# A diffusion step on eight cores: the filter ahead of the norm in the first stage, and the last modulation tiles loaded by GpSimd

## The diff under test

In the first stage the loads are issued in another order: half of w3 and the first decay tile ahead of x, x in two halves with a decay tile between. The tables of the first five units are issued by GpSimd once the second tile of x is in. The filter network and the four pairs of order 0 come ahead of the norm on every engine; the squares of x and their sums stand among them, the sums of the three column blocks side by side in one bank. The rows of 1/rms are made behind the first unit. The sixteen modulation tiles are multiplied four at a time behind units 0 to 3, one of each column block, all into one bank, and are turned behind unit 4; the norm starts one unit later. The tiles lie in four places that are used once and a ring of six: SyncE loads the first ten, GpSimd the last six (`late_mod`), each once the tile six before it has been multiplied, in GpSimd's own order of work. The diff, cut to its core (the places in memory, the second half of the sums of squares and the turn's operands are left out):

```diff
-    Q = 4
-    MOD_TILES, MOD_FREE, MOD_SLOTS = 16, 7, 12
+    MOD_TILES, MOD_ONCE, MOD_RING = 16, 4, 6
+    MODS_OF = [range(4 * m, 4 * m + 4) for m in range(4)]
+    MOD_TURN = 4
+    NORM_AT = 5
...
+        def mod_slot(n):
+            return n if n < MOD_ONCE else MOD_ONCE + (n - MOD_ONCE) % MOD_RING
+
+        def mod_load(n):
+            return n // 4 if n < MOD_ONCE + MOD_RING else n // 4 + 1
+
+        def mod_tile(n):
+            return n % 4, n // 4
...
         def _(sp):
             def load_mod(n):
-                if n >= MOD_SLOTS:
-                    sp.wait_ge(mod_mm, n - MOD_SLOTS + 1)
-                elif n == MOD_FREE:
+                if n == 0:
                     sp.wait_ge(net_mm, 2)
-                elif n == MOD_FREE + 1:
+                elif n == 1:
                     sp.wait_ge(net_h, 4)
-                elif n == MOD_FREE + 3:
-                    sp.wait_ge(w3_sum, 2)
-                sp.dma_start(ws[n % MOD_SLOTS][:], g.d["w_mod1"][n]).then_inc(mod_in[n % MOD_SLOTS], 16)
+                elif n == MOD_ONCE:
+                    sp.wait_ge(sq_mm, 5)
+                elif n == MOD_ONCE + 4:
+                    sp.wait_ge(sq_mm, KD)
+                q, kk = mod_tile(n)
+                sp.dma_start(ws[mod_slot(n)][:], g.d["w_mod1"][q * (MOD_TILES // 4) + kk]).then_inc(mod_in[mod_load(n)], 16)
+
+            def load_w3(o):
+                sp.dma_start(w3_raw[:, :, o], g.d["filt_w3"][:, :, o]).then_inc(w3_in[o], 16)
+
+            def load_decay(p):
+                sp.dma_start(decay[:, 2 * p:2 * p + 2], g.d["decay"][:, 2 * p:2 * p + 2]).then_inc(decay_in[p], 16)
+
+            def load_x(k):
+                sp.dma_start(x[k][:], g.d["xT"][k]).then_inc(x_in[k], 16)
 
             for dst, src in ((emb, g.d["emb"]), (w1, g.d["filt_w1"]), (vec, g.d["filt_vec"]), (w2, g.d["filt_w2"])):
                 sp.dma_start(dst[:], src).then_inc(net_in, 16)
+            load_w3(0)
             for dst, src in ((cond, g.d["cond_cols"]), (lam, g.d["lam"])):
                 sp.dma_start(dst[:], src).then_inc(cond_in, 16)
-            for k in range(KD):
-                sp.dma_start(x[k][:], g.d["xT"][k]).then_inc(x_in[k], 16)
-            sp.dma_start(w3_raw[:], g.d["filt_w3"]).then_inc(w3_in, 16)
-            for p in range(PAIRS):
-                sp.dma_start(decay[:, 2 * p:2 * p + 2], g.d["decay"][:, 2 * p:2 * p + 2]).then_inc(decay_in[p], 16)
+            load_decay(0)
             sp.dma_start(bias[:], g.d["hy_bias"]).then_inc(bias_in, 16)
-            for n in range(MOD_FREE):
+            for k in range(4):
+                load_x(k)
+            load_decay(1)
+            for k in range(4, KD):
+                load_x(k)
+            load_decay(2)
+            load_decay(3)
+            load_w3(1)
+            for n in range(MOD_ONCE):
                 load_mod(n)
             sp.dma_start(g.silu[:], g.d["cond_rows"]).then_inc(rows_in, 16)
             sp.dma_start(wf[:], g.d["wf"]).then_inc(wf_in, 16)
+            for n in range(MOD_ONCE, MOD_ONCE + MOD_RING):
+                load_mod(n)
...
-            for n in range(MOD_FREE, MOD_SLOTS):
-                load_mod(n)
             for dst, src in zip(g.consts, (g.d["conv"], g.d["mask_own"], g.d["q_cos"], g.d["q_sin"])):
                 sp.dma_start(dst[:], src).then_inc(g.const_in, 16)
-            for n in range(MOD_SLOTS, MOD_TILES):
-                load_mod(n)
...
+            def late_mod(n):
+                q, kk = mod_tile(n)
+                pool.dma_start(ws[mod_slot(n)][:], g.d["w_mod1"][q * (MOD_TILES // 4) + kk]).then_inc(mod_in[mod_load(n)], 16)
+
...
-            pool.wait_ge(w3_in, 16)
+            pool.wait_ge(x_in[1], 16)
             for m in range(TAB_SLOTS):
                 load_table(m)
             for s in range(PAIRS):
...
                 if m < ODD_UNITS:
                     fold_back(PAIRS + m)
                 next_table(m)
-            pool.wait_ge(made_const, 3)
+                if m < len(MODS_OF):
+                    for n in MODS_OF[m]:
+                        if MOD_ONCE <= n < MOD_TILES - MOD_RING:
+                            pool.wait_ge(mod_mm, n + 1)
+                            late_mod(n + MOD_RING)
+            pool.wait_ge(made_const, 2)
...
             def square_sum(k):
 
                 pe.wait_ge(squared, k + 1)
-                rows_ = slice(32 * (k % Q), 32 * (k % Q) + 32)
                 for i, (at, m) in enumerate(ROW_BANKS):
-                    mm = pe.matmul(late_bank[i][rows_, 0:m], g.ones[:, 0:32], sq[k][:, at:at + m], start=k < Q, stop=k >= Q)
+                    mm = pe.matmul(sum_bank[32 * i:32 * i + 32, 0:m], g.ones[:, 0:32], sq[k][:, at:at + m], start=k == 0,
+                                   stop=k == KD - 1)
                 mm.then_inc(sq_mm, 1)
...
-                    mm = pe.matmul(bank[n // 4][:, at % 512:at % 512 + m], rt[0:m, n:n + 1].to_broadcast([m, P]),
+                    mm = pe.matmul(late_bank[n // 4][:, at % 512:at % 512 + m], rt[0:m, n:n + 1].to_broadcast([m, P]),
                                    g.ident[0:m, 0:m], start=True, stop=True)
                     if n % 4 == 3 or n == len(TILES) - 1:
                         mm.then_inc(rows_mm, 1)
 
-            def mod_unit(n):
-
-                q, kk = divmod(n, MOD_TILES // 4)
-                if n == 0:
+            def mod_units(some):
+
+                if 0 in some:
                     pe.wait_ge(silu_cols, 1)
-                if kk == 0 and q < NB:
-                    pe.wait_ge(rows_out, q + 1)
-                pe.wait_ge(mod_in[n % MOD_SLOTS], 16 * (n // MOD_SLOTS + 1))
+                for load in sorted({mod_load(n) for n in some}):
+                    pe.wait_ge(mod_in[load], 16 * sum(mod_load(n) == load for n in some))
                 for i in range(2):
-                    k = 2 * kk + i
-                    rows_ = slice(32 * (k % Q), 32 * (k % Q) + 32)
-                    mm = pe.matmul(mod_bank(q)[rows_, 0:512], silu[:, k:k + 1].to_broadcast([P, 32]), ws[n % MOD_SLOTS][:, i],
-                                   start=k < Q, stop=k >= Q)
-                mm.then_inc(mod_mm, 1)
+                    for n in some:
+                        q, kk = mod_tile(n)
+                        k = 2 * kk + i
+                        mm = pe.matmul(sum_bank[32 * q:32 * q + 32, 0:512], silu[:, k:k + 1].to_broadcast([P, 32]),
+                                       ws[mod_slot(n)][:, i], start=k == 0, stop=k == KD - 1)
+                        if i:
+                            mm.then_inc(mod_mm, 1)
...
-                if o == 0 and hp < 2:
+                if hp == 0:
                     pe.wait_ge(w3_sum, 1)
+                    pe.wait_ge(net_h, 3)
+                elif hp == PAIRS:
+                    pe.wait_ge(net_h, 4)
                 elif hp == 2 * PAIRS:
                     pe.wait_ge(w3_sum, 2)
+                    pe.wait_ge(rows_out, len(ROW_BANKS))
...
-                        pe.wait_ge(mod_out, n + 1)
+                        pe.wait_ge(var, 1)
...
             pe.matmul(bank[2][:, 0:4 * HD], g.ones[0:1, :], lam[:], start=True, stop=True).then_inc(lam_mm, 1)
-            for k in range(3):
-                square_sum(k)
             for i in range(len(NET)):
                 layer(1, i)
-            for k in range(3, KD):
-                square_sum(k)
-            token_sum()
-            half_taps(0)
-            half_taps(1)
-            pe.wait_ge(net_pre, 2 * len(NET))
-            pe.wait_ge(done, 2)
-            rows()
-            for hp in range(2, 2 * PAIRS):
+            for hp in range(2 * PAIRS):
                 half_taps(hp)
-                for n in range(2):
-                    mod_unit(2 * (hp - 2) + n)
+                if hp == 1:
+                    for k in range(4):
+                        square_sum(k)
+                elif hp == 3:
+                    for k in range(4, KD):
+                        square_sum(k)
+                elif hp == 5:
+                    token_sum()
             for m in range(2 * M):
                 unit(m)
+                if m == 0:
+                    rows()
+                if m < len(MODS_OF):
+                    mod_units(MODS_OF[m])
+                elif m == MOD_TURN:
+                    mod_turn()
                 if m < ODD_UNITS:
                     for i in range(2):
                         half_taps(2 * (PAIRS + m) + i)
-                if m == 0:
-                    for n in range(12, MOD_TILES):
-                        mod_unit(n)
-                elif m == 1:
-                    mod_turn()
                 k = m - (2 * M - KD // 2)
...
-            square(0)
             for i in range(2):
                 sine(0, i)
-                square(1 + i)
-            for i in range(2):
-                pre(1, i)
-            square(3)
-            square(4)
-            for i in range(2):
-                sine(1, i)
-                square(5 + i)
-            square(7)
+            pre(1, 0)
```

(179 more changed lines are left out.)

## What the kernel has to compute

```python
mod = jax.nn.silu(c) @ w_ada + b_ada              # (6 * 1024); shift1, scale1 are its first 2,048
h = _rmsnorm(x, norm1_g) * (1.0 + scale1) + shift1
...
h = jnp.sin(fr * (emb @ w1 + b1))                 # filter network, L = 1024 times
h = jnp.sin(fr * (h @ w2 + b2))
h = (h @ w3).reshape(L, 2, HYENA_ORDER, D_HYENA)  # taps, two orders, forward and backward
h = h * jnp.exp(-t * jnp.abs(deltas))[:, None, None, :]
fwd, bwd = h[:, 0], h[:, 1]
two_sided = jnp.concatenate([fwd[:1] + bwd[:1], fwd[1:], zeros, bwd[1:][::-1]], axis=0)
hf = jnp.fft.rfft(two_sided, axis=0)
```

## Baseline

| what | value |
|---|---|
| median of 3 runs | 995.6 us (993.83 to 1001.64) |
| the profiled execution | 989.69 us, span of its slowest core 987.9 us |
| spans of the eight cores | 974.4 to 987.9 us |
| TensorE (PE) busy | 902.5 us, 91% of the span |
| VectorE, ScalarE, GpSimd busy | 639.1, 358.7, 115.2 us |
| data moved | 180.19 MB, mean 182 GB/s |

### One profiled run, no edit

One profiled execution on the slowest core, in us unless ns is written; L12 is line 12 of the kernel. 1 busy time (PEld: TensorE's weight loads), 2 busy tenths in 40 slices (PEclk: granted clock), 3 DMA queues, 4 the chain that ended last, 5 costly groups with the idle time before them and its releaser, 6 DMA issues. The chain is left out here.

```text
span 987.9 us, 13487 instructions; the slowest of 8 cores (974.4 to 987.9 us)
## 1 busy us (share of the span) xinstructions
PE 902.5 (91%) x5170; PEld 746.9 (76%) x5170; DVE 639.1 (65%) x976; ACT 358.7 (36%) x577; POOL 115.2 (12%) x156
## 2 busy tenths in 40 slices
PE   6889989997899998999999997999979987999996
PEld 2324437886888887888888876878768986999995
DVE  4678837777665256756666566776775268799652
ACT  5411433543445033324242334211111046677540
POOL 0335300111000000000000000241142000000000
PEclk9989999999899999999999978999999998999998
DMA  7962744797644643234332353896496786587720
GB/s 242 320 216 89 227 180 129 245 269 204 209 146 145 225 129 97 81 87 122 91 97 71 85 171 101 282 299 193 137 321 236 258 292 226 172 267 256 269 84 29
DMA packets 57783, 180.19 MB, mean 182 GB/s; under 512 B 8374, under 2 KB 13976, under 8 KB 57208
## 3 DMA queue, kind: packets, MB, share of 16 engines
q1 hardware_dynamic: 42904, 125.21, 40.0%
q0 software_dynamic: 14816, 54.12, 17.8%
HBM read 156.74 MB, written 17.67 MB: 177 GB/s over the span
## 5 line engine op out<-in xcount | busy, mean ns | idle before, releaser
L143 DVE TENSOR_TENSOR sequence_wlo<-sequence_raw,sequence_whi 128x1024 fp32r<-128x1024 f32 x52 | 62.9, 1218 | 49.9 <-ACT sequence_whi L138 49.9
L2153 DVE TENSOR_TENSOR tl_wlo<-hy_raw,tl_whi 128x1024 fp32r<-128x1024 f32 x72 | 86.7, 1219 | 7.0 <-ACT tl_whi L2100 7.0
L138 ACT ACTIVATE sequence_whi<-sequence_raw 128x1024 fp32r<-128x1024 f32 x52 | 54.7, 1058 | 85.3 <-PE own_u L104 36.3
L2100 ACT ACTIVATE tl_whi<-hy_raw 128x1024 fp32r<-128x1024 f32 x72 | 75.3, 1051 | 23.9 <-PE weights_b L113 15.9
L457 PE MATMUL st_b<-st_fold,st_tab 128*128 128x512 f32 x136 | 66.0, 638 | 8.6 <-DVE st_ob L681 4.9
L102 PE MATMUL at_proj<-sequence_whi,sequence_hhi 128*128 128x256 f32 x224 | 65.8, 294 | 4.3 <-DVE at_v L1495 4.3
L1462 DVE TENSOR_REDUCE at_nmax<-at_s 86x1 f32<-86x1280 f32 x32 | 46.1, 1480 | 30.6 <-PE at_s L1313 30.6
L1409 ACT ACTIVATE at_e<-at_s,at_nmax 86x1280 f32<-86x1280 f32 x32 | 42.3, 1322 | 59.2 <-DVE at_nmax L1462 59.2
L103 PE MATMUL at_proj<-sequence_wlo,sequence_hhi 128*128 128x256 f32 x224 | 63.3, 283 | 0.0
L104 PE MATMUL at_proj<-sequence_whi,sequence_hlo 128*128 128x256 f32 x224 | 63.2, 282 | 0.0
L457 PEld LDWEIGHTS st_b<-st_fold,st_tab 128*128 128x128 f32 x136 | 27.0, 203 | 44.9 <-issue 43.4
(11 more groups left out here) (300 smaller groups left out, 2263.9 us busy)
## 6 DMA issues: line engine op xcount, KB each, us to landing
hy_raw<-in_w_tail SPq DMA_DIRECT2D x84, 512.0 KB, 5.0
hy_tab<-in_hy_tab POOLq DMA_DIRECT2D x44, 512.0 KB, 5.8
sequence_raw<-in_w_inputs SPq DMA_DIRECT2D x36, 512.0 KB, 6.4
st_ws<-in_w_mod SPq DMA_DIRECT2D x16, 512.0 KB, 13.2
ip_wa<-in_w_adaT POOLq DMA_DIRECT2D x16, 512.0 KB, 8.4
sequence_raw<-in_w_kv SPq DMA_DIRECT2D x16, 512.0 KB, 4.4
at_wa<-in_w_adaT POOLq DMA_DIRECT2D x16, 512.0 KB, 4.6
s_spec<-st_ob SPq DMA_DIRECT2D x28, 256.0 KB, 3.8
```

Source lines behind the costliest of these rows:

```text
L138: act.activation(g.w_hi[:, j % SLOTS], g.raw[j % RAW][:], ACT.Copy).then_inc(g.hi_done, 1)
L143: pool.tensor_tensor(g.w_lo[:, j % SLOTS], g.raw[j % RAW][:], g.w_hi[:, j % SLOTS], ALU.subtract).then_inc(g.lo_done, 1)
L2100: act.activation(w_hi[(j - WHOLE) % SLOTS][:], raw[j % RAW][:], ACT.Copy).then_inc(hi_done, 1)
L2153: dve.tensor_tensor(w_lo[s][:], raw[j % RAW][:], w_hi[s][:], ALU.subtract).then_inc(lo_done, 1)
```

## Forecast, written ahead of the run

The first stage was taken as bound by a chain, then by TensorE. Earlier first unit -16, moved work +8.5 and waits +18 gave +10.5, less about 1 us of overlap: 1005 us, range 992 to 1015.

## On the chip

Change in run time: +1.8%.

| | before | after |
|---|---|---|
| median of 5 runs, same chip | 1001.64 us (993.83 to 1003.5) | 1017.24 us (1014.98 to 1019.17) |
| ratio, 95% interval | | 1.0184 (1.0123 to 1.0244) |
| profiled execution, its longest core | 989.69 us, span 987.9 | 1014.98 us, span 1012.9 |
| spans of the cores | 974.4 to 987.9 us | 994.3 to 1012.9 us |

The account below looks back on a forecast made before the run.

Parts of the forecast that it names:

- the price of the waits: TensorE's stalls for late modulation tiles among the first four filter units: 10 us, then 8 us more, 18 in the sum.
- the time from issue to landing: Late modulation tiles on GpSimd's queue: a 512 KB load takes 5.8 us, so tile 11, issued at 28, lands at 34.
- the first filter unit would start 16 us earlier: First stage: network, half of w3 and first decay tile come first, so the unit starts at about 48.5, not 64.4 us.
- the two waits: TensorE stalls 10 us for tile 11, issued after folding pair 5, and 8 us for tile 15, after pair 6.
- the issue of tile 11: On GpSimd, after folding back pair 5: about 28 us behind the first unit, landing at 34; TensorE needs it at 24.
- the modulation and rows now behind the first unit: All sixteen tiles (6 us more) and norm rows (2.5 us) among the first four units: the work costs 8.5 us.
- one for one: First stage to about 150 us: TensorE hardly rests, so time added to its queue moves the stage's end equally.
- 1 us of overlap: Taken off the first stage's sum of +10.5 us: about 1 us.
- The rival named in the prediction: Late tiles land before TensorE asks, or stalls replace existing waits: -16 + 8.5 leaves 988 us; faster by over 1%, 0.14.
- Its other half: The rival's second way to 988 us: stalls for the late tiles are taken from waits that existed anyway.

## Looking back

### Why the direction was right and the time was not

The main cause of the loss is two waits of TensorE for modulation tiles (512 KB of the modulation's weights each), whose loads GpSimd issues late: 23.3 us on core 6 of the profiled execution, 22.6 to 24.1 on every core. GpSimd works its queue in order, and the change puts the issue of tiles 10 to 13 behind its folding of pair 5 of the filter's taps, and of tiles 14 and 15 behind pair 6. With the issue moved ahead of the folding the waits fell to 5.8 us on core 6 and the kernel to 1.004 times before, from 1.0184; without the late loads it took 0.9955; the old kernel with such waits added and nothing else took 1.0163.

The prediction was 1005 us, 9.4 above the 995.6 then known, in a range of 992 to 1015. The change took 1017.24 beside 1001.64, and by ratio costs 18 us. A part of the miss is the base: 9.4 on top of 1001.64 would have been 1011. The rest is the loss itself, nearly twice what was forecast. The step that failed is the price of the waits, 18 us forecast and 23.3 measured, and in it the time from issue to landing. Point by point:

- It said that the first filter unit would start 16 us earlier, at 48.5, since the filter network no longer waits behind the squares of x. It started at 49.3 on core 6, 14.1 earlier, and 15.4, 15.2 and 9.4 earlier on cores 4, 5 and 7. The mechanism is right; the gain was 13.5 in the mean of these four cores.
- It named the two waits, their order and their cause, and gave 10 and 8 us. They took 12.5 and 10.8 on core 6. It placed the issue of tile 11 some 28 us behind the first unit, and so it was (28.7). But it took 5.8 us for the landing, the median of other 512 KB tiles (the wave tables of a later stage). TensorE went on 7.4 us after the issue of tile 11 began (78.0 to 85.43) and 8.2 after that of tile 15 (97.3 to 105.50), which makes up 4 of the 5.3 us; the six loads took 6.3 to 9.8 us from issue to landing, 7.7 in the median. Why they landed later than the wave tables was not tried. By the Trainium skill, "DMA: Bandwidth & Descriptors", section on the anatomy of one DMA on the GpSimd path, a transfer takes about 2.0 us plus its bytes at 436 GB/s; that gives an estimate of 3.2 us for one 512 KB tile. This trace shows far more, and its number decides.
- It said that the modulation and rows now behind the first unit cost 8.5 us. The kernel without late tiles started its first unit 14.9 us earlier than before and ended the stage 8.5 us earlier, so on core 6 the work and all else that moved cost 6.4 (on core 7 only 2.1). Somewhat too much.
- It left out what a wait does to the work behind it. The sixteen matmul records of a modulation step took 1.92 us in the kernel without late tiles, at a granted clock of 1.00 (2.4 GHz; 71.6 to 73.5 and 79.0 to 80.9 us), and 3.64 behind each wait, at 0.50 (1.2 GHz; 85.4 to 89.1 and 105.5 to 109.1 us), after TensorE had stood still for 12.5 and 10.8 us. The Trainium skill, "TensorE: Matmul & The Clock Gate", section "HAM oscillation — how this bites in real kernels", says that a wait for data can throttle TensorE again so that the next tile starts cold; here the trace agrees. Of the 62.0 us from the first unit to the fifth, 27.7 are more than in the kernel without late tiles: 23.3 of waiting and 4.4 of slower matmuls.
- It said that time added to TensorE's queue behind the first unit moves the end one for one, less about 1 us of overlap. On core 6 only 22.4 of these 27.7 us were left at the end of the stage (from the first unit to the end 134.4 us, and 112.0 without the late tiles). Before, TensorE waited once more behind the fifth unit, for VectorE to empty a place that the units write to:

```profile
130.20 7.08 PE L457 MATMUL st_b<-st_fold,st_tab 128*128 128x512 f32 x12 [4.21 <-DVE st_ob L681]
```

This wait is gone with the change, and it was 2.6 us in the kernel without late tiles. So 5.3 us were made up and 4.4 added. The two nearly cancel on core 6, and that the 1 us came out about right there is luck.

In the mean of cores 4 to 7, which kept their clock, the end of the stage moved by 17.8 us: -13.5 for the earlier first unit, 23.4 for the waits, and 8.0 for moved work, slower matmuls and what was made up. The forecast had -16, 18 and 7.5. So of the 8 us by which it fell short, 5.4 are the waits, 2.5 the gain, and 0.5 the rest.

The slowest of eight cores decides the time, and some cores ran at a lower clock. In the profiled execution of the change cores 0 to 3 had a mean clock of 0.928 to 0.932 and spans of 1005.8 to 1012.9 us; cores 4 to 7 had 0.948 to 0.952 and 994.3 to 1004.1. The kernel before has such cores too, but not always: of its 17 executions beside the experiments, the five without took 988.2 to 990.9 us, and the twelve with a pair of them 996.9 and more, 1003.0 in the median. The change had them in every execution. So the loss of 18 us may hold a few us of this; the change's own cost, read from cores that kept their clock, is 17.8 us in one execution each, and no run separates the two better.

The rival named in the prediction, late tiles that land in time and 988 us, is near what is left once the waits are gone: 992.28 us without the late loads. Its other half, stalls that are taken from waits that existed anyway, came true for the 4.2 us shown above. With the tiles issued ahead of the folding 5.8 us of waits are left, and the gain of the earlier first unit is just used up: the stage ended at 169.4 us, before at 169.0.

### What to carry to other kernels

A load that an in-order engine issues is as late as the slowest thing ahead of it in that queue: place the issue right behind the event that frees its buffer, not at the end of the engine's step. When a wait moves the work that the next issue depends on, count the chain twice. Take a landing time from loads like the ones that are planned, as another tile's median was 2 us short here. Add the slow matmuls behind a wait to its price, and take off the later waits that it fills.

### What the runs showed of the hardware

Some pairs of cores ran a long stretch at a granted clock of 0.81. Here are windows of core 3 and of core 5 in the profiled execution of the change.

```profile
core 3: us, PE busy (x) PEld busy (x) DVE busy (x) ACT busy (x) POOL busy (x), PEclk, DMA share, GB/s
...
160.00:200.00 40.00, 39.58 (x142) 28.65 (x141) 22.82 (x34) 11.70 (x21) 1.59 (x3) 0.81 0.37 120
200.00:240.00 40.00, 39.37 (x202) 35.63 (x202) 28.35 (x45) 15.00 (x24) 5.84 (x10) 0.81 0.82 265
240.00:280.00 40.00, 39.45 (x210) 36.08 (x209) 33.94 (x68) 20.36 (x32) 6.23 (x11) 0.81 0.74 209
```

```profile
core 5: us, PE busy (x) PEld busy (x) DVE busy (x) ACT busy (x) POOL busy (x), PEclk, DMA share, GB/s
...
160.00:200.00 40.00, 38.15 (x183) 30.15 (x183) 29.81 (x45) 13.92 (x24) 1.59 (x3) 1.00 0.53 169
200.00:240.00 40.00, 38.83 (x230) 35.00 (x229) 29.00 (x49) 17.68 (x29) 8.85 (x15) 1.00 0.90 271
```

A pair at a mean clock under 0.945 was in 12 of the 17 executions of the kernel before, and in all 22 of the three experiments (10 with the tiles issued ahead, 8 without the late tiles, 4 of the old kernel with waits). In all five executions of the change two pairs, four cores, were at 0.922 to 0.932. It was there in the kernel without late tiles too, so it doesn't need the waits; what brings it was not tried.
